# Input stage of a decoder layer: sample rows in column groups, an earlier latent norm, heads in pairs, earlier key gathers

### What is the reference?

```python
def rmsnorm(x, g):
    y = x * lax.rsqrt(jnp.mean(x * x, axis=-1, keepdims=True) + EPS)
    return y * g

def project_inputs(h, pos, lw):                      # 512 prompt rows, and 32 sample rows, same weights
    z = jnp.einsum('bsd,dn->bsn', h, lw['w_in'])     # 1024 -> 256 + 128 + 32 + 512 + 512 + 512 + 8
    cq, ckv, kr, fq, fk, fv, fl = jnp.split(z, IN_SPLITS, axis=-1)
    cq = rmsnorm(cq, lw['g_q_lora'])
    q = jnp.einsum('bsr,rhd->bshd', cq, lw['w_uq'])  # 8 heads of 64 + 32
    q_nope, q_rope = q[..., :QK_NOPE], q[..., QK_NOPE:]
    q_abs = jnp.einsum('bshn,hcn->bshc', q_nope, lw['w_uk'])   # 64 -> 128 for each head
    q_rope = rope(q_rope, pos)
    c_kv = rmsnorm(ckv, lw['g_kv_lora'])
    k_rope = rope(kr, pos)
    logf = jax.nn.log_sigmoid(fl + lw['b_forget'])
    return dict(q_abs, q_rope, c_kv, k_rope, fq, fk, fv, logf)

def decoder_layer(x, c, pos, attend, lw):
    mod = (jax.nn.silu(c) @ lw['w_ada'] + lw['b_ada']).reshape(b, 6, 1, d)
    h = rmsnorm(x, lw['g_pre_mix']) * (1 + scale_m) + shift_m
    pr = project_inputs(h, pos, lw)
    o_lat, o_fox = attend(pr)       # MLA and forgetting attention, causal for the prompt; the samples
                                    # also see 4096 cached positions each, by a page table
    mixed = concat(o_lat @ w_uv, o_fox) @ lw['w_o']
    x = x + gate_m * rmsnorm(mixed, lw['g_post_mix'])
    h2 = rmsnorm(x, lw['g_pre_ffn']) * (1 + scale_f) + shift_f
    return x + gate_f * rmsnorm(hier_moe(h2, lw), lw['g_post_ffn']), pr   # 32 experts, top 2 in the top group
```

### What was edited?

The sample tile of each slice is computed as four quarters of the slice's columns, each in its own 32-column group of the array and with its result on its own 32 partitions, and is evicted by four copies. The latent norm runs on ScalarE and VectorE as soon as slice 0 is out. `w_uq` is loaded with the 64-wide parts of all heads first and the 32-wide parts behind them. Heads are formed two at a time, on 128 partitions, and absorbed by two matmuls on partitions 0 to 63 and 64 to 127; ScalarE takes the even copies and VectorE the odd ones, with a rotation of one q tile between two copies. The sample rows of all heads are done together. The first four key gathers wait for the last use of the ring (`ring_used` 16) and not for `prep_done`; the scratch of the preparation moves behind the slots.

```diff
--- before.py
+++ after.py
@@ -224,8 +224,9 @@
         wuq = split(sb(2 * 768, plus(R2, 3208)), b=768)
         wuk = split(sb(H * NOPE, plus(R2, 4744)), b=NOPE)
         krrep = split(sb(PT * P, plus(R2, 5256)), b=P)
-        wukT = split(sb(H * KL, SCR), b=KL)
-        qnT = sb(TOK, plus(SCR, 1024))
+        wukT = split(sb(H // 2 * KL, plus(SCR, 8192)), b=KL)
+        qnT = [sb(SEQ, plus(SCR, 8704 + SEQ * i)) for i in range(2)]
+        qnTs = split(sb(H // 2 * RS, plus(SCR, 8704 + 2 * SEQ)), b=RS)
         tmp = [split(sb(NT * H * 16, plus(R2, 6144 + 640 * i)), b=16) for i in range(3)]
         qrrep = split(sb(H * 4 * R, plus(R2, 6144)), b=4 * R)
         g9 = split(sb(4 * D, HT0), b=D)
@@ -364,7 +365,10 @@
                     at = head + (i - 1) * FW
                     sp.dma_start(ring[n % 3][:, :, :], w_in[:, :, at:at + FW]).then_inc(sem(f"ring{n % 3}"), 16)
             sp.wait_ge(sem("modT"), 1)
-            sp.dma_start(wuq[:, :, :], a["w_uq"][0].rearrange("(k p) h n -> p k (h n)", p=P)).then_inc(sem("wu_in"), 16)
+            w_uq = a["w_uq"][0].rearrange("(k p) h n -> k p h n", p=P)
+            for k in range(2):
+                sp.dma_start(wuq[:, k, 0:H * NOPE].rearrange("p (h n) -> p h n", h=H), w_uq[k, :, :, 0:NOPE]).then_inc(sem("wu_in"), 16)
+                sp.dma_start(wuq[:, k, H * NOPE:].rearrange("p (h n) -> p h n", h=H), w_uq[k, :, :, NOPE:NOPE + R]).then_inc(sem("wu_in"), 16)
             sp.dma_start(wuk[:, :, :], a["w_uk"][0].rearrange("h c n -> c h n")).then_inc(sem("wu_in"), 16)
             sp.dma_start(wuv[:, :, :], a["w_uv"][0].rearrange("h c v -> c h v")).then_inc(sem("wu_in"), 16)
 
@@ -495,6 +499,14 @@
             def flat(v):
                 return v.rearrange("p a b -> p (a b)")
 
+            def keys(b, n):
+                c = n % NC
+                gather(flat(slot[n % 4]), fk_rows if n < NC else fv_rows,
+                       c_idx[:, c * NB + b:c * NB + b + 1], sem(f"slot{n % 4}"))
+
+            pool.wait_ge(sem("ring_used"), 16)
+            for n in range(4):
+                keys(0, n)
             pool.wait_ge(sem("prep_done"), 3)
 
             for b in range(NB):
@@ -516,9 +528,8 @@
                             pool.wait_ge(sem(f"t_ready{U.bank(last)}"), U.before(last, mb) + 1)
                         else:
                             pool.wait_ge(sem("fox_pv"), NC * mb + mn_ - NC + 1)
-                    c = n % NC
-                    gather(flat(slot[n % 4]), fk_rows if n < NC else fv_rows,
-                           c_idx[:, c * NB + b:c * NB + b + 1], sem(f"slot{n % 4}"))
+                    if b or n >= 4:
+                        keys(b, n)
             pool.wait_ge(sem("mixT_d"), PT)
             pool.wait_ge(sem("mixT_a"), PT)
             pool.memset(x[:, PT, :], 0.0).then_inc(sem("x_zeroed"), 1)
@@ -628,28 +639,53 @@
             norm_stats(0)
             act.wait_ge(sem("modT"), 1)
             modulate(0)
+            def z_out(n):
+                i, t = n // NT, n % NT
+                d = zdst(i, t)
+                w = d.shape[1]
+                if t < PT:
+                    act.activation(d, bank(n % 4)[:, 0:w], ACT.Copy).then_inc(sem("z_a"), 1)
+                else:
+                    for g in range(4):
+                        l = act.activation(d[:, g * w // 4:(g + 1) * w // 4], bank(n % 4)[RS * g:RS * g + RS, 0:w // 4], ACT.Copy)
+                    l.then_inc(sem("z_a"), 1)
+
+            def latent_norm():
+                for t in range(NT):
+                    if t:
+                        act.wait_ge(sem("lsq"), 2 * t)
+                    act.activation(bank(6, 256), zc[:, t, 0:QL], ACT.Square, accum_out=st[:, 10 + t:11 + t]).then_inc(sem("lsq"), 1)
+                    act.activation(bank(7, 128), zc[:, t, QL:QL + KL], ACT.Square, accum_out=st[:, 15 + t:16 + t]).then_inc(sem("lsq"), 1)
+                act.wait_ge(sem("lms"), 2)
+                act.activation(st[:, 10:20], st[:, 10:20], ACT.Sqrt).then_inc(sem("lrt"), 1)
+                gate = tmp[1].rearrange("p a b -> p (a b)")[:, 0:NT * H]
+                act.wait_ge(sem("forget_d"), 1)
+                act.activation(gate, gate, ACT.Exp, scale=-1.0).then_inc(sem("forget_a"), 1)
+                act.wait_ge(sem("forget_d"), 2)
+                act.activation(gate, gate, ACT.Ln).then_inc(sem("forget_a"), 1)
+
             for n in range(0, 20, 2):
                 act.wait_ge(sem("z_ps"), n + 1)
                 if n == 0:
                     act.wait_ge(sem("z_zero"), 2)
-                i, t = n // NT, n % NT
-                d = zdst(i, t)
-                act.activation(d, bank(n % 4)[0:rows[t], 0:d.shape[1]], ACT.Copy).then_inc(sem("z_a"), 1)
-
-            act.wait_ge(sem("z_d"), 10)
-            act.wait_ge(sem("z_a"), 10)
-            for t in range(NT):
-                if t:
-                    act.wait_ge(sem("lsq"), 2 * t)
-                act.activation(bank(6, 256), zc[:, t, 0:QL], ACT.Square, accum_out=st[:, 10 + t:11 + t]).then_inc(sem("lsq"), 1)
-                act.activation(bank(7, 128), zc[:, t, QL:QL + KL], ACT.Square, accum_out=st[:, 15 + t:16 + t]).then_inc(sem("lsq"), 1)
-            act.wait_ge(sem("lms"), 2)
-            act.activation(st[:, 10:20], st[:, 10:20], ACT.Sqrt).then_inc(sem("lrt"), 1)
-
-            act.wait_ge(sem("forget_d"), 1)
-            act.activation(tmp[1].rearrange("p a b -> p (a b)")[:, 0:NT * H], tmp[1].rearrange("p a b -> p (a b)")[:, 0:NT * H], ACT.Exp, scale=-1.0).then_inc(sem("forget_a"), 1)
-            act.wait_ge(sem("forget_d"), 2)
-            act.activation(tmp[1].rearrange("p a b -> p (a b)")[:, 0:NT * H], tmp[1].rearrange("p a b -> p (a b)")[:, 0:NT * H], ACT.Ln).then_inc(sem("forget_a"), 1)
+                z_out(n)
+                if n == 4:
+                    act.wait_ge(sem("z_d"), 2)
+                    act.wait_ge(sem("z_a"), 3)
+                    latent_norm()
+            act.wait_ge(sem("vec_in"), 80)
+            act.wait_ge(sem("qn_ps"), 1)
+            act.activation(qnTs[:, :, :], split(bank(6, H // 2 * RS), b=RS), ACT.Copy).then_inc(sem("qn"), 1)
+            for p in range(H // 2):
+                act.wait_ge(sem("qn_ps"), p + 2)
+                if p >= 2:
+                    act.wait_ge(sem("qabs_ps"), p)
+                act.activation(qnT[p % 2], bank(p % 2), ACT.Copy).then_inc(sem("qn"), 1)
+                if p:
+                    act.wait_ge(sem("qabs_ps"), p + 1)
+                    act.activation(qabsT[:, 2 * p - 2, 0:SEQ], bank(2), ACT.Copy).then_inc(sem("qabs"), 1)
+            act.wait_ge(sem("qabs_ps"), H // 2 + 1)
+            act.activation(qabsT[:, H - 2, 0:SEQ], bank(2), ACT.Copy).then_inc(sem("qabs"), 1)
             act.wait_ge(sem("prep_done"), 3)
             act.wait_ge(sem("rows_out"), 160)
             for b in range(NB):
@@ -898,9 +934,13 @@
                     n = i * NT + t
                     if n >= 4:
                         pe.wait_ge(sem("z_a" if n % 2 == 0 else "z_d"), (n - 4) // 2 + 1)
-                    r = rows[t]
                     for k in range(KD):
-                        l = mm(bank(n % 4)[0:r, 0:w], hT[:, k, t * P:t * P + r], ring[(12 + i) % 3][:, k, 0:w], k == 0, k == KD - 1)
+                        if t < PT:
+                            l = mm(bank(n % 4)[:, 0:w], hT[:, k, t * P:t * P + P], ring[(12 + i) % 3][:, k, 0:w], k == 0, k == KD - 1)
+                        else:
+                            for g in range(4):
+                                l = mm(bank(n % 4)[RS * g:RS * g + RS, 0:w // 4], hT[:, k, SEQ:TOK],
+                                       ring[(12 + i) % 3][:, k, g * w // 4:(g + 1) * w // 4], k == 0, k == KD - 1)
                     l.then_inc(sem("z_ps"), 1)
                     if t == NT - 1:
                         pe.wait_ge(sem("z_ps"), n + 1)
@@ -919,12 +959,11 @@
             def done(l):
                 l.then_inc(sem("prep_ps"), 1)
 
-            pe.wait_ge(sem("wu_in"), 48)
-            for g in range(2):
-                tb = turn()
-                for h in range(4):
-                    l = tr(tb[0:NOPE, h * P:(h + 1) * P], wuk[:, 4 * g + h, :])
-                done(l)
+            pe.wait_ge(sem("wu_in"), 96)
+            tb = turn()
+            for p in range(H // 2):
+                l = tr(tb[:, p * P:(p + 1) * P], wuk[:, 2 * p:2 * p + 2, :].rearrange("p h n -> p (h n)"))
+            done(l)
             pe.wait_ge(sem("lat_norm"), 1)
             for t in range(NT):
                 tb = turn()
@@ -941,6 +980,8 @@
             for t in range(PT):
                 l = tr(tb[:, t * P:(t + 1) * P], krrep[:, t, :])
             done(l)
+            pe.wait_ge(sem("z_a"), 10)
+            pe.wait_ge(sem("z_d"), 10)
             tb = turn()
             tr(tb[:, 0:RS], ckvn[0:RS, PT, :])
             tr(tb[0:R, RS:2 * RS], krn[0:RS, PT, :])
@@ -957,27 +998,41 @@
             tb = turn()
             done(mm(tb[0:H, 0:RS], lfn[0:RS, PT, :], C["negtri_new"][0:RS, :]))
 
```

(92 more changed lines are left out.)

### What did one profiled run look like?

How to read it: one execution, slowest core, us unless ns; L and a number is a source line. 1 busy time by engine, 2 the same in 40 slices (tenths; PEclk the granted TensorE clock), 3 DMA queues, 4 the chain that set the end, 5 groups by cost and what they waited for, 6 DMA issues and landing times. The chain is left out here.

```text
span 1594.5 us, 32797 instructions
## 1 busy us (share of the span) xinstructions
PE 1352.7 (85%) x14265; PEld 874.4 (55%) x14265; DVE 531.6 (33%) x1321; ACT 317.3 (20%) x698; POOL 226.0 (14%) x258
## 2 busy tenths in 40 slices
PE   4989997839899898989898998989854999899881
PEld 1225342426566666656666666664544877777770
DVE  0122002444344444444444444443330222222226
ACT  2001002002323232323223232322210111111112
POOL 1000000011121212121221212110003111111110
PEclk8998999769999999999999999999956999999995
DMA  9880201018474848476573847466060999999964
GB/s 303 290 288 0 85 0 56 10 68 319 163 280 150 285 157 288 160 271 223 189 282 149 285 163 270 145 215 217 0 214 16 316 320 323 310 325 323 314 188 175
DMA packets 135269, 324.33 MB, mean 203 GB/s; under 512 B 17478, under 2 KB 84886, under 8 KB 117603
## 3 DMA queue, kind: packets, MB, share of 16 engines
q1 hardware_dynamic: 106380, 157.38, 29.9%
q0 software_dynamic: 28768, 165.20, 29.2%
HBM read 319.13 MB, written 19.66 MB: 212 GB/s over the span
## 5 line engine op out<-in xcount | busy, mean ns | idle before, releaser
L850 PE MATMUL ps<-region 128*32 128x128 f32 (+8 forms) x11932 | 1036.3, 347 | 102.5 <-DMA region<-in_w_down_dram 22.7
L850 PEld LDWEIGHTS ps<-region 128*32 128x32 f32 (+4 forms) x11932 | 614.1, 120 | 465.6 <-issue 356.3
L853 PE MATMUL ps<-region 128*128 128x128 f32 (+3 forms) x2333 | 380.0, 294 | 107.5 <-DMA region<-h_rows,region 24.2
L853 PEld LDWEIGHTS ps<-region 128*128 128x128 f32 (+3 forms) x2333 | 267.0, 149 | 220.9 <-issue 148.2
L1661 DVE COPY region<-ps 128x512 f32<-128x512 f32 x128 | 88.5, 692 | 149.0 <-PE ps L853 149.0
L668 ACT ACTIVATE region<-ps 128x512 f32<-128x512 f32 x128 | 76.6, 598 | 309.3 <-PE ps L853 309.3
L492 POOL DMA_INDIRECT region<-in_cache_fox_v_dram,region x64 | 60.0, 938 | 336.1 <-PE ps L850 238.5
L1950 DVE COPY region<-ps 128x768 f32<-128x768 f32 x32 | 30.7, 958 | 211.7 <-PE ps L853 211.7
L492 POOL DMA_INDIRECT region<-in_cache_fox_k_dram,region x64 | 60.3, 942 | 203.8 <-PE ps L853 127.6
L692 ACT ACTIVATE region<-ps,region 128x128 f32<-128x128 f32 (+3 forms) x64 | 33.8, 528 | 183.3 <-DVE region L1695 99.2
L560 POOL DMA_INDIRECT y_rows<-region x32 | 30.0, 937 | 263.7 <-DVE region L1959 252.2
(11 more groups left out here) (236 smaller groups left out, 548.5 us busy)
## 6 DMA issues: line engine op xcount, KB each, us to landing
region<-in_w_gate_dram SPq DMA_DIRECT2D x32, 1024.0 KB, 10.5
region<-in_w_up_dram SPq DMA_DIRECT2D x32, 1024.0 KB, 14.0
region<-in_w_down_dram SPq DMA_DIRECT2D x32, 1024.0 KB, 15.2
region<-in_w_ada_dram SPq DMA_DIRECT2D x12, 2048.0 KB, 8.0
region<-in_w_in_dram SPq DMA_DIRECT2D x3, 2048.0 KB, 8.1
region<-in_x_prompt_dram SPq DMA_DIRECT2D x2, 2048.0 KB, 12.3
region<-in_w_o_dram SPq DMA_DIRECT2D x4, 1024.0 KB, 4.8
region<-y_rows SPq DMA_DIRECT2D x8, 512.0 KB, 6.3
```

What stands on the lines that cost most here:

```text
L850: return pe.matmul(out, l, r, start=start, stop=stop, skip_group_check=True)
L853: return pe.transpose(out, in_, ident[0:in_.shape[0], 0:in_.shape[0]])
```

### How long did it take before?

| what | before |
|---|---|
| median of three runs | 1596.36 us |
| the profiled execution | 1596.38 us, span 1594.5 us |
| TensorE busy | 1352.7 us (85%) |
| VectorE, ScalarE, GpSimd busy | 531.6, 317.3, 226.0 us |
| mean DMA rate | 203 GB/s |
| projection, 130.3 to 267.1 us | TensorE busy 135.83 of 136.80 us |
| latent norm, 267.1 to 281.4 us | TensorE busy 1.04 of 14.30 us |
| transposes, cumulative sums, rope part of q, 281.4 to 299.3 us | TensorE busy 17.13 of 17.90 us |
| heads, 299.3 to 333.9 us | TensorE 26.66, VectorE 13.51 of 34.60 us |
| rotation of q, 333.9 to 347.5 us | VectorE 10.96 of 13.60 us |
| from the barrier to the loop's first transpose, 347.5 to 355.7 us | GpSimd 5.80 of 8.20 us |

### What was predicted before the run?

From projection to the loop's first batch, the core was taken as bound by TensorE, then by TensorE waiting for VectorE, with nothing beside it. Terms 17 + 13 + 5 + 17 + 8 + 7 = 67 us gave 1529 us, between 1514 and 1549.

### Faster or slower?

Run time went down by 3.9%.

| what | before | after |
|---|---|---|
| median | 1596.35 us (4 runs) | 1531.91 us (4 runs, 1522.39 to 1543.27) |
| ratio after to before | | 0.9607, 95% interval 0.9555 to 0.9659 |
| span of the profiled execution | 1594.5 us | 1520.6 us |
| mean granted TensorE clock in it | 0.931 | 0.944 |
| first projection instruction to the loop's first transpose | 225.3 us | 155.4 us |

The kernel is faster by about 4%, 64 us by the medians. The profiled execution of the kernel after is the fastest of its four, so its span differs from that of before by more, 73.9 us; 69.9 us of that lie between the projection and the loop.

The account below looks back on a forecast made before the run.

Parts of the forecast that it names:

- Sample tiles: In the projection: sample rows, about 26 us, come to 7 to 11 us in four column groups; 17 us less.
- Latent norm: Between projection and transposes: TensorE's idle time of about 13 of 14.3 us goes as the norm moves beside slices.
- Transposes and sums at full clock: Stage after the norm, 17.9 us at clock 0.57: TensorE arrives at full clock, all but copy-tied transposes halves; 5 us less.
- Heads in pairs: Heads stage, 34.6 us: 32 wide instructions instead of 48, 13.7 us, plus about 4 us to start; 17 us less.
- Rotations and key gathers: Before the loop: four of five rotations run between heads, 8 us less; keys already there at loop start, 7 us less.
- a clock at 1.2 GHz for most of the projection: Strongest way to no gain: narrow tiles or tighter waits lower TensorE's clock, remaining 110 us stretch, giving about 1630 us.

### Why was the prediction right?

The forecast was 1529 us, 67 us less; measured were 1531.91 us, 64 us less by the medians and 69.9 us less on the path from the projection to the loop. The main cause is that this path had nothing beside it, and that each of the four parts took its own piece out of it: overlap in the array, an idle gap, TensorE work and round trips between engines, and a wait for a DMA. Together they shortened it from 225.3 to 155.4 us. Undoing one part at a time made the path longer by 20.1 us (sample quarters in one column group), 15.2 us (norm late), 25.7 us (heads one by one with the rotations behind) and 10.7 us (key gathers late), 71.7 us together against the 69.9 us that the whole change had saved. Of these, 1.5 us (norm late) and 3.1 us (gathers late) are a lower clock in those executions; without them it is 67.1 us. So the parts add to within 3 us.

Term by term:

- **Sample tiles, forecast 17 us.** The projection fell by 20.9 us. A 512-wide slice fell from 34.69 to 29.59 us, three times 5.1 us, and the first, narrower slice by 5.7 us, of which 1.5 us is a clock that rose sooner; so the tiles gave about 19.4 us. The narrow instructions overlap 3.6 times: the same 192 of them occupied 5.9 us in four column groups and 21.5 us in one. The forecast put all 256 at 7 to 11 us, and they took 7.6 us, but the row that it gave for this does not lead there: eight narrow instructions in 0.42 us make 13 us for 256. That row is a burst of eight, and a single one lasts 0.27 us from start to end; in the projection's longer runs of them eight took 0.25 us. This term came out near partly by luck.
- **Latent norm, forecast 13 us.** The stretch of 14.3 us is gone, and the 512-wide slices beside which the norm now runs are not a hundredth of a microsecond longer. With the norm late the path grew by 13.7 us beside the clock.
- **Transposes and sums at full clock, forecast 5 us, measured 1.7 us.** This term was mis-sized. (0.6 us of what is missing is bookkeeping: four transposes of `w_uk` moved into this stage from that of the norm.) The forecast took it that a TensorE that arrives at full clock keeps it. In the kernel after, the granted clock fell to 0.50 (1.2 GHz) about 3 us into the stage and stayed there for 6.8 us. Ahead of the fall TensorE was busy only 1.98 of 3.3 us between copies, and idle for 1.00 us at most at a time:

```profile
246.70:250.00 3.30, 1.98 (x12) 1.24 (x12) 2.92 (x8) 0.00 (x0) 2.33 (x3) 0.97 0.41 55
250.00:253.80 3.80, 3.61 (x21) 2.94 (x21) 1.96 (x4) 0.00 (x0) 1.59 (x2) 0.50 0.95 366
253.80:258.30 4.50, 3.87 (x11) 0.88 (x11) 1.67 (x6) 0.00 (x0) 0.00 (x0) 0.68 1.02 424
```

  Three altered kernels have the same instructions up to the end of this stage. In two of them the clock fell likewise (heads one by one, 16.3 us; rotations behind the pairs, 16.2 us). The third, with its rotations behind the pairs and all copies on VectorE, kept the full clock, and there the stage took 13.8 us: 4.1 us less than before the change. What decides between the two is open. The columns are stretch, length, TensorE, weight loads, VectorE, ScalarE, GpSimd, clock, DMA share, GB/s.

```profile
249.80:253.10 3.30, 1.99 (x13) 1.25 (x13) 2.92 (x8) 0.00 (x0) 2.34 (x3) 1.00 0.31 55
253.10:256.00 2.90, 2.18 (x22) 1.80 (x22) 1.85 (x5) 0.00 (x0) 1.59 (x2) 1.00 0.98 347
256.00:259.00 3.00, 2.37 (x11) 0.65 (x9) 1.67 (x6) 0.00 (x0) 0.00 (x0) 1.00 1.04 429
259.00:263.60 4.60, 4.60 (x20) 3.29 (x20) 2.11 (x6) 0.00 (x0) 0.00 (x0) 1.00 1.01 419
```

- **Heads in pairs, forecast 17 us.** The stage went from 34.6 to 16.6 us, 18.0 us less. TensorE's busy time fell by 11.9 us (26.66 to 14.74) and its idle time by 6.1 us. The forecast counted wide instructions, 48 down to 32. That holds for the q matmuls (32 down to 16), but the 16 wide instructions of the absorption are as many as before and occupy half the time, before and then after:

```profile
L850 PE MATMUL ps<-region 64*128 64x512 f32 x16 | 9.0, 641 | 7.9 <-DVE region L1596 7.9
L886 PE MATMUL ps<-region 64*128 64x512 f32 x16 | 4.5, 638 | 1.8 <-DVE region L1657 1.0 <-DVE region L1675 0.9
```

  Each lasts as long as before (641 and 638 ns), so the two absorptions of a pair, on partitions 0 to 63 and 64 to 127, overlap: the last four instructions took 1.13 us from the first start to the last end, where four one behind another at the projection's 0.42 us each would take about 1.7 us (an estimate). That the second engine for the copies matters little is shown: with all copies back on one engine the stage took 17.0 us, but one head at a time on that engine 34.8 us. The 6.1 us of idle time went with half the round trips and with q matmuls issued two pairs ahead; no run separates these two.
- **Rotations and key gathers, forecast 8 and 7 us.** The last 21.8 us before the loop became 6.7 us, 15.1 us less. With the rotations back behind the pairs the path was 7.4 us longer; with the gathers back behind the barrier TensorE waited 7.6 us more.

The sum was right partly because errors cancel: the projection and the norm's stretch gave 5 us more than forecast, the transposes 3 us less. The way in which it could have failed, a clock at 1.2 GHz for most of the projection, did not come: the granted clock was 0.99 there.

By the medians 64 us of the 69.9 us arrived. Only the fastest of the four executions of the kernel after was profiled, so no trace shows where the others lost time, but their clock goes with it: 1522, 1527, 1537 and 1543 us at mean clocks of 0.944, 0.939, 0.931 and 0.927. Behind the loop's start the same code can differ by that much. It took 1234.4 us in the profiled execution of the kernel after and 1238.8 us before, but 1257.7 us in the kernel that only has the rotations behind, at a lower clock. The loop's second pass in the kernel after, and then in that one, with the same columns as above:

```profile
384.20:473.20 89.00, 81.00 (x1062) 55.17 (x1060) 37.98 (x99) 24.96 (x58) 17.81 (x19) 0.98 0.63 223
```

```profile
389.90:478.90 89.00, 85.40 (x957) 55.81 (x955) 32.96 (x78) 23.62 (x55) 15.01 (x16) 0.84 0.50 174
```

TensorE is busier at clock 0.84 and does a tenth less in the same 89 us. Why the clock was lower in one execution than in another is open; no experiment here varies it.

### What carries over to other kernels?

Look first for a serial stretch with nothing beside it: what is removed there reaches the end (64 of 69.9 us here by the medians), and the pieces can be sized from rows one at a time and added. Matmuls with 32 output rows use one of four column groups of the array, and splitting their columns over all four gave 3.6 times here, for four small copies in place of one; two matmuls with 64 input rows each, on different halves of the partitions, overlapped as well. A cost per instruction read from a short burst is not the cost in a stream: eight narrow instructions took 0.42 us in the one and 0.25 us in the other. Give a term that rests on a kept clock less weight than one that rests on removed work; and where single executions differ by as much as the part in question, compare stretches in traces and not totals.

### What did the runs show of the hardware?

- The overlap of four column groups was 3.6 times for matmuls of 128 and 3.5 times for 106 float32 columns (5.9 against 21.5 us, 1.7 against 6.0 us), while the profile shows each instruction as long from start to end as in a single group (274 and 273 ns).
- Two matmuls with 64 input rows, on partitions 0 to 63 and 64 to 127, overlapped too: the 16 wide instructions of the absorption occupied 4.5 us in pairs and 9.0 us one head at a time, at 638 and 641 ns each.
- The granted clock can differ between executions at the same place and with the same work: after the projection it fell to 0.50 for 6.8 us in the kernel after and stayed at 1.00 in a kernel whose instructions are the same up to there, with TensorE busy 1.98 and 1.99 of 3.3 us ahead of it. The stage took 16.2 and 13.8 us.
- Four gathers of 1 MB beside 2.6 MB of row stores brought the DMA share of a stage bound by TensorE and VectorE from 0.50 to 0.88 and slowed it by nothing that shows (16.2 us with them, 16.4 us without, both at a mean clock of 0.79).
